# A two-layer transformer in float32: x, parameters and weights laid out by the host, x's operand halves made straight from h

**Profiler page.** How to read it: one execution, slowest core, us unless ns; L and a number is a source line. 1 busy time by engine, 2 the same in 40 slices (tenths; PEclk the granted TensorE clock), 3 DMA queues, 4 the chain that set the end, 5 groups by cost and what they waited for, 6 DMA issues and landing times.

```text
span 2063.5 us, 33605 instructions
## 1 busy us (share of the span) xinstructions
PE 2008.8 (97%) x11663; PEld 1757.6 (85%) x11663; DVE 1456.8 (71%) x1992; ACT 1016.0 (49%) x1226; POOL 193.7 (9%) x255
## 2 busy tenths in 40 slices
PE   7999999999999999999999789999999999999998
PEld 5787888888888888888898658888888888888887
DVE  7775577887887887555565777887787787765554
ACT  4455445555555555443444674555545545544343
POOL 4202121000000000101120122200000000001110
PEclk9999999999999999999999899999999999999998
DMA  5558266656656655566577305666656666666553
GB/s 187 147 184 214 92 185 201 186 176 197 196 177 201 185 179 191 187 204 191 188 216 244 113 27 181 196 190 189 190 180 184 201 190 183 196 187 191 190 189 111
DMA packets 192935, 372.30 MB, mean 180 GB/s; under 512 B 11455, under 2 KB 18876, under 8 KB 192860
## 3 DMA queue, kind: packets, MB, share of 16 engines
q1 hardware_dynamic: 190236, 360.45, 56.2%
q0 software_dynamic: 2624, 10.83, 2.1%
HBM read 362.84 MB, written 8.39 MB: 180 GB/s over the span
## 4 chain that ended last, share of the span: by engine, by line
PE 90%; DVE 3%; issue 1%; ACT 0%; DVEq 0%; ACTq 0%
PE ps L444 56%; PE ps L447 30%; PE ps L676 1%; PE ps L674 1%; DVE scores_sb L1276 1%; DVE probs L1305 1%; PE ps L475 1%; PE ps L474 1%; PE ps L473 1%; PE ps L637 0%; PE ps L683 0%; DVE w_lo L1089 0%; DVE q_nope L1224 0%; PE ps L761 0%; PE ps L685 0%
## 5 line engine op out<-in xcount | busy, mean ns | idle before, releaser
L1089 DVE TENSOR_TENSOR w_lo<-raw,w_hi 128x1024 fp32r<-128x1024 f32 (+1 forms) x682 | 829.1, 1230 | 514.5 <-ACT w_hi L820 491.5
L444 PE MATMUL ps<-op_in,w_hi 128*128 128x512 f32 x3248 | 1118.9, 392 | 7.1 <-DVE w_lo L1089 5.2
L820 ACT ACTIVATE w_hi<-raw 128x1024 fp32r<-128x1024 f32 (+1 forms) x682 | 714.9, 1054 | 814.9 <-PE ps L447 650.4
L447 PE MATMUL ps<-op_in,w_lo 128*128 128x256 f32 x3248 | 883.7, 282 | 0.0
L444 PEld LDWEIGHTS ps<-op_in,w_hi 128*128 128x128 f32 x3248 | 598.0, 188 | 121.4 <-issue 4.1
L447 PEld LDWEIGHTS ps<-op_in,w_lo 128*128 128x128 f32 x3248 | 615.3, 189 | 17.0
L444 PE MATMUL ps<-op_ffn,w_hi 128*128 128x512 f32 x1408 | 486.2, 390 | 0.0
L447 PE MATMUL ps<-op_ffn,w_lo 128*128 128x256 f32 x1408 | 391.8, 282 | 0.0
L444 PEld LDWEIGHTS ps<-op_ffn,w_hi 128*128 128x128 f32 x1408 | 262.2, 188 | 52.9
L447 PEld LDWEIGHTS ps<-op_ffn,w_lo 128*128 128x128 f32 x1408 | 266.1, 189 | 2.7
L1495 POOL TENSOR_TENSOR cg<-h 128x1024 f32 (+1 forms) x15 | 43.5, 2898 | 1500.1 <-DVE h L1345 1500.1
(11 more groups left out here) (184 smaller groups left out, 1246.9 us busy)
## 6 DMA issues: line engine op xcount, KB each, us to landing
raw<-ffn_w_in SPq DMA_DIRECT2D x352, 512.0 KB, 4.1
raw<-ffn_w_out SPq DMA_DIRECT2D x176, 512.0 KB, 4.6
raw<-swa_w_qkv SPq DMA_DIRECT2D x40, 512.0 KB, 4.4
raw<-mla_w_o SPq DMA_DIRECT2D x32, 512.0 KB, 4.6
raw<-swa_w_o SPq DMA_DIRECT2D x32, 512.0 KB, 4.4
raw<-mla_w_in SPq DMA_DIRECT2D x18, 512.0 KB, 4.3
raw<-mla_w_kvb SPq DMA_DIRECT2D x16, 512.0 KB, 3.8
raw<-mla_w_qb SPq DMA_DIRECT2D x16, 384.0 KB, 3.4
```

What stands on the lines that cost most here:

```text
L444: return mm(ps[:, bank, 0:2 * T], whi, op, start=start, stop=stop)
L447: return mm(ps[:, bank, 0:T], wlo, op[:, 0, :], start=False, stop=False)
L820: f(w_hi[s][:, 0:cols], raw[s][:, 0:cols], ACT.Copy).then_inc(hi_ready, 1)
L1089: v.tensor_tensor(w_lo[s][:, 0:cols], raw[s][:, 0:cols], w_hi[s][:, 0:cols].bitcast(F32), ALU.subtract).then_inc(lo_ready, 1)
```

**Starting point.**

| what | value |
|---|---|
| time, median of 3 runs | 2066.03 us (2065.89 to 2067.9) |
| span of the profiled execution | 2063.5 us |
| PE (TensorE matmuls) busy | 2008.8 us, 97% |
| DVE (VectorE) busy | 1456.8 us, 71% |
| ACT (ScalarE) busy | 1016.0 us, 49% |
| POOL (GpSimd) busy | 193.7 us, 9% |
| the chain that ended last | PE 90%, DVE 3%, issue 1% |
| mean granted TensorE clock | 0.992 |
| DMA moved | 372.30 MB, mean 180 GB/s, 192935 packets (192860 of them under 8 KB) |
| loading a weight chunk | 4.1 us in the median from issue to landing (ffn_w_in) |
| DVE `cv<-h,par` (the gains), x64 | 1152 ns each |

**Computes.**

```python
# D_MODEL 2048, SEQ 256, DEPTH 2, D_FF 5632; layer 0 mixes with _mla, layer 1 with _swa_sinks
def reference(x, positions, rel_bias, ...):
    h = x
    for i in range(DEPTH):
        a = _rmsnorm(h, norm_mix[i])          # a gain per feature, over the root mean square per token
        y = _mla(a, ...) if i == 0 else _swa_sinks(a, ...)
        h = h + y
        h = h + _conv_ffn(_rmsnorm(h, norm_ffn[i]), ffn_w_in[i], ffn_conv_w[i], ffn_conv_b[i], ffn_w_out[i])
    return _rmsnorm(h, final_norm)

def _mla(h, positions, w_in, g_q, g_kv, w_qb, w_kvb, w_o):
    lat = h @ w_in                            # [256, 2048] @ [2048, 1088]
    ...                                       # two latents with norms, rotary embedding, 16 heads, @ w_o
```

**Modification.** The host lays out x as `xt`, features on the partitions, and it is loaded straight into `h`. The parameters come transposed and are loaded into `par`. All weights come as one array in the order of the chunks, each chunk 128 rows of 4 KB, and the loads of SyncE become one loop. The transposes of x and of the parameters on TensorE and their copies on ScalarE go. ScalarE makes the high half from `h` with the gain as its scale, a tile at a time; VectorE makes the low half in one operation a tile, `h * gain - high`; the gains' multiplies and `cv` take no part in it. GpSimd's squares wait for the load of x in place of the copy.

```diff
             ph = PH["a_in"]
-            pe.wait_ge(par_ready, 1)
...
                     if g == 1 and c == 0:
                         pe.wait_ge(norm_root_taken, 1)
-                        pe.wait_ge(par_ready, 2)
...
-                    if g == 0 and c == 5:
-                        conv_parameters()
...
+            def x_tiles(q):
+                sp.dma_start(h[:, 4 * q:4 * q + 4, :], xt[:, 4 * q * T:4 * (q + 1) * T]).then_inc(x_in[q], 16)
+
+            def load(n, cols=CH):
                 s = n.mod(SLOTS)
                 if n.i is not None or n.c >= SLOTS:
                     sp.wait_ge(lo_ready, (n - (SLOTS - 1)).v)
-                sp.dma_start(raw[s][:, 0:tiles * cols].rearrange("p (k c) -> p k c", k=tiles),
-                             w[row:row + tiles * P, sl(col, cols)].rearrange("(k p) c -> p k c", p=P)
-                             ).then_inc(raw_full[s], 16)
+                sp.dma_start(raw[s][:, 0:cols], weights[sl(n.times(P), P), 0:cols]).then_inc(raw_full[s], 16)
+
+            sp.dma_start(par[:, 0:P], params[:, 0:P]).then_inc(par_in, 16)
+            x_tiles(0)
+            load(Lin(0))
+            x_tiles(1)
+            load(Lin(1))
+            x_tiles(2)
+            load(Lin(2))
+            x_tiles(3)
+            load(Lin(3))
+            sp.dma_start(ident[:, :], c_ident).then_inc(c_in, 16)
+            sp.dma_start(par[:, P:PC_END], params[:, P:PC_END]).then_inc(conv_in, 16)
...
+            repeat(sp, 0, (CHUNKS - rest) // SLOTS, lambda i: [load(Lin(rest + k, SLOTS, i)) for k in range(SLOTS)])
...
-            act.wait_ge(par_transposed, 1)
-            f(par[:, 0:PC_END0], ps[:, 0, 0:PC_END0], ACT.Copy).then_inc(par_ready, 1)
+            act.wait_ge(par_in, 16)
             for q in range(4):
-                for j in range(2):
-                    act.wait_ge(x_transposed, 2 * q + j + 1)
-                    f(h[:, 4 * q + 2 * j:4 * q + 2 * j + 2, :],
-                      ps[:, 4 + 2 * (q % 2) + j, :].rearrange("p (m t) -> p m t", m=2), ACT.Copy).then_inc(h_in, 1)
+                act.wait_ge(x_in[q], 16)
+                for m in range(4 * q, 4 * q + 4):
+                    z = f(op_in[:, m, 0, :], h[:, m, :], ACT.Copy, scale=par[:, PC_MIX + m:PC_MIX + m + 1])
+                z.then_inc(operand_hi, 1)
                 split(Lin(q))
-                op_high(Lin(OP0["x"] + q), op_in[:, 4 * q:4 * q + 4, 0, :])
...
-            dve.wait_ge(par_ready, 1)
+            dve.wait_ge(par_in, 16)
             for q in range(4):
-                dve.wait_ge(h_in, 2 * q + 2)
-                gains(Lin(q), lambda j: h[:, 4 * q + j, :], Lin(PC_MIX + 4 * q))
+                dve.wait_ge(x_in[q], 16)
+                dve.wait_ge(operand_hi, q + 1)
+                for m in range(4 * q, 4 * q + 4):
+                    z = v.scalar_tensor_tensor(op_in[:, m, 1, :], h[:, m, :], par[:, PC_MIX + m:PC_MIX + m + 1],
+                                               op_in[:, m, 0, :].bitcast(F32), ALU.mult, ALU.subtract)
+                z.then_inc(operand_lo, 1)
                 split(Lin(q))
-                operand(Lin(q), op_in, Lin(4 * q))
```

More of the change, by code:

```diff
@@ L165, in loop, with build @@
         self.n, self.at = n0 + (end - start) * per, None
-def build(nc, x, positions, rel_bias, small, conv_par, mla_w_in, mla_w_qb, mla_w_kvb, mla_w_o,
-          swa_w_qkv, swa_b_v, swa_sinks, swa_w_o, ffn_w_in, ffn_w_out, c_ident, c_rot, c_invf, c_mask,
+def build(nc, xt, positions, rel_bias, params, weights, swa_b_v, swa_sinks, c_ident, c_rot, c_invf, c_mask,
           c_onehot, out):
@@ L230, in build @@
     xr = place("xr", [P, 2, T], F32, ra + 22016)
-    xt = place("xt", [P, 2, T], F32, ra + 24064)
+    xc = place("xc", [P, 2, T], F32, ra + 24064)
     xk = place("xk", [P, T], F32, ra + 26112)
@@ L247, in build @@
     op_lat = place("op_lat", [P, 8, 2, T], F32R, r_o)
-    xin = place("xin", [P, 2, D], F32, rg)
-    praw = place("praw", [P, 7, P], F32, rg + 16384)
     onehot = place("onehot", [BUCKETS + 1, 384], F32, rg + 20480)
@@ L293, in build @@
         const_set = sem("const_set")
[L294 to L297, removed]
         bias_row_product = sem("bias_row_product")
@@ L360, in _ @@
         def _(sp):
-            sp.dma_start(ident[:, :], c_ident).then_inc(c_in, 16)
-            sp.dma_start(praw[0:PC_END0, 0, :], small).then_inc(par_in, 16)
-            def load(n, w, row, col, tiles=2, cols=COLS):
+            def x_tiles(q):
+                sp.dma_start(h[:, 4 * q:4 * q + 4, :], xt[:, 4 * q * T:4 * (q + 1) * T]).then_inc(x_in[q], 16)
+            def load(n, cols=CH):
                 s = n.mod(SLOTS)
@@ L386, in _ @@
[L386 to L402, removed]
@@ L403, in _ @@
[L403 to L423, removed]
@@ L424, in _ @@
-            stream(PH["b_out"], swa_w_o, KT, two_groups)
-            stream(PH["f1_in"], ffn_w_in[1], KT, gate_val)
-            stream(PH["f1_out"], ffn_w_out[1], FT, two_groups)
+                sp.dma_start(raw[s][:, 0:cols], weights[sl(n.times(P), P), 0:cols]).then_inc(raw_full[s], 16)
[6 more added lines that the diff above has]
+            load(Lin(2))
@@ new lines, in _ @@
+            x_tiles(3)
+            load(Lin(3))
+            sp.dma_start(ident[:, :], c_ident).then_inc(c_in, 16)
+            sp.dma_start(par[:, P:PC_END], params[:, P:PC_END]).then_inc(conv_in, 16)
+            sp.dma_start(rot[:, :], c_rot).then_inc(rope_in, 16)
+            sp.dma_start(invf[:, :], c_invf).then_inc(rope_in, 16)
+            sp.dma_start(posi[:, :], bass.AP(positions.tensor, 0, [[0, P], [1, T]])).then_inc(rope_in, 16)
+            sp.dma_start(onehot[:, :], c_onehot).then_inc(rope_in, 16)
@@ L428, in _ @@
+            sp.dma_start(relb[0:BUCKETS, :], rel_bias).then_inc(rope_in, 16)
+            for c in range(SLOTS, PH["a_q"].c0):
+                load(Lin(c))
+            for c in range(PH["a_q"].c0, PH["a_q"].c1):
+                load(Lin(c), 2 * QCOLS)
+            rest = PH["a_kv"].c0
+            repeat(sp, 0, (CHUNKS - rest) // SLOTS, lambda i: [load(Lin(rest + k, SLOTS, i)) for k in range(SLOTS)])
             for k in range(4):
@@ L548, in _ @@
             pe.wait_ge(banks_free, 2)
+            pe.wait_ge(c_in, 16)
             mm(ps[0:HEADS_B, 6, 0:384], relb[:, :], onehot[:, :], start=True, stop=True).then_inc(bias_row_product, 1)
@@ L835, in op_high @@
             def op_high(k, dst):
-                act.wait_ge(operand_in_cv, (k + 1).v)
+                act.wait_ge(operand_in_cv, (k - 3).v)
                 f(dst, cv[:, :, :], ACT.Copy).then_inc(operand_hi, 1)
@@ L865, in _ @@
                 split(Lin(c), CH if c < ph.n else 2 * QCOLS)
[L866 to L869, removed]
                 if c == 10:
@@ L1196, in _ @@
                 if c == 19:
-                    dve.wait_ge(operand_in_cv, OP0["lat"] + 1)
+                    dve.wait_ge(operand_in_cv, OP0["lat"] - 3)
                     over_rms(Lin(1), 4, cg[:, :, :], inv_rms).then_inc(lat_ready, 1)
@@ L1211, in rope_finish @@
             def rope_finish(r, bank, x, dst):
-                done(v.tensor_tensor(xt[:, 0, :], x, cos[:, :], ALU.mult))
+                done(v.tensor_tensor(xc[:, 0, :], x, cos[:, :], ALU.mult))
                 dve.wait_ge(rope_rotated, (r + 1).v)
-                v.tensor_tensor(xt[:, 1, :], ps[:, bank, 0:T], sin[:, :], ALU.mult).then_inc(rope_read, 1)
+                v.tensor_tensor(xc[:, 1, :], ps[:, bank, 0:T], sin[:, :], ALU.mult).then_inc(rope_read, 1)
                 done.sync()
                 dve.wait_ge(rope_read, (r + 1).v)
-                v.tensor_tensor(dst, xt[:, 0, :], xt[:, 1, :], ALU.add).then_inc(q_rope_ready, 1)
+                v.tensor_tensor(dst, xc[:, 0, :], xc[:, 1, :], ALU.add).then_inc(q_rope_ready, 1)
                 dve.wait_ge(q_rope_ready, (r + 1).v)
@@ L1420, in _ @@
             dve.wait_ge(const_set, 2)
-            dve.wait_ge(par_ready, 2)
+            dve.wait_ge(conv_in, 16)
             ffn_in(PH["f0_in"], 0, OP0["f0_in"])
@@ L1505, in _ @@
             for q in range(4):
-                pool.wait_ge(h_in, 2 * q + 2)
+                pool.wait_ge(x_in[q], 16)
                 squares(h[:, 4 * q:4 * q + 4, :], up[:, :, 0:T], sqa, q)
@@ L1670 @@
     from concourse.bass_utils import run_bass_kernel_spmd as run
-    shape = {
-        "x": (T, D), "positions": (1, T), "rel_bias": (BUCKETS, HEADS_B), "small": (PC_END0, P),
-        "conv_par": (PC_END - PC_CONVW, P), "mla_w_in": (D, 2 * RANK + 2 * ROPE),
-        "mla_w_qb": (RANK, HEADS_A * (NOPE + ROPE)), "mla_w_kvb": (RANK, HEADS_A * (NOPE + VDIM)),
-        "mla_w_o": (HEADS_A * VDIM, D), "swa_w_qkv": (D, QKV_B), "swa_b_v": (1, T),
-        "swa_sinks": (1, HEADS_B), "swa_w_o": (HEADS_B * DH, D),
-        "ffn_w_in": (2, D, 2 * FF), "ffn_w_out": (2, FF, D),
-    }
@@ L1680 @@
-    nc = bacc.Bacc("TRN2", target_bir_lowering=False, num_devices=1)
-    rows = lambda *names: np.concatenate([np.asarray(inputs[n]).reshape(-1, P) for n in names])
```

(55 more changed lines are left out.)

**Effect.** New time over old: 0.9973, so close to no change.

The changed kernel takes 2060.9 us (median of 11 runs, 2058.99 to 2063.52) beside 2066.5 us before: a ratio of 0.9973 with a 95% interval of 0.9965 to 0.998. It is faster, by 5.6 us, where I had forecast 14.

A forecast was written before the change was run, and what follows sets the result against it. TensorE was taken to bound the kernel, with only the opening able to give time: first group's end 51 - 36 = 15 us gained, less 1 us for the latents' norms, so 2066 - 14 = 2052 us, range 2046 to 2058 us.

The forecast's parts named there:

- forecast 14: Whole kernel: a gain of 15 us in the opening, less 1 us for what follows in the latents' norms.
- A quarter of the operand with its weight split: Opening, after the change: VectorE needs 1.9 + 1.2 = 3.1 us a quarter, so chunk 3 can start by 20 us.
- VectorE's four steps of a quarter: Opening, after the change: 0.48 us each; with a split of about 1.2 us the first quarter ends near 10.5 us.
- the first group of the first product: TensorE's first eight chunks after the change: 8 x 2.77 = 22.2 us plus 3 us allowed, ending near 36 us.
- ScalarE's four scaled copies of the first quarter: Opening, after x's first quarter lands at 5 to 6 us: an estimate of 0.4 us each, ending near 7.3 us.
- The transposes of the convolution's parameters: First group before the change: six transposes on TensorE add 1.5 us, priced from eight of x in 1.97 us.
- TensorE is the bound: From 400 to 900 us TensorE is busy all the time: 2885 matmuls, a chunk of 16 taking 2.77 us.
- the loads have slack: From 400 to 900 us, longer rows in the loads should be worth nothing.
- The 3 us that I allowed for slow matmuls at the start: First group after the change: 3 us on top of 22.2 us, for slow TensorE matmuls after the idle start.
- The end of the first group before: Kernel before: five chunks from 35.55 us end at 49.4 us; with 1.5 us of transposes, near 51 us.
- The rival that I had named: Second group: late loads or angle computation give the 15 us back and add 3, 2069 us; slower by over 0.2%: 0.02.

**Why the direction was right and the size was not.**

**Main cause.** The opening is paced by VectorE, and nearly all of VectorE's steps on x there are held up by one of GpSimd's operations, which square and sum x at the same time. The new operation, `h * gain - high` on a tile, takes 480 to 492 ns with GpSimd's squares left out and 476 to 2111 ns (median 860) in the changed kernel. A quarter of the operand with its weight split therefore cost 6.15 us (15.03 to 21.18 us) where I had forecast 3.1, against 6.9 us before. With GpSimd's squares of x left out and a constant put in place of their sum, the changed kernel took 2050.38 us in place of 2060.9, and the old one 2055.01 in place of 2067.11. That hidden cost stands in both kernels, and so the change gains about as little without it (4.6 us) as with it (5.6 us).

**The step that failed.** I priced VectorE's four steps of a quarter at 0.48 us each, from rows of a later stage in which GpSimd was nearly idle (6.92 us busy from 400 to 900 us), and the split at 1.2. In the first three quarters they took 4.29 to 4.56 us and 1.75. So the first group of the first product, which I had ending near 36 us, ended near 46.5. The old kernel's rows carried the waiting, the new kernel's estimate did not, and the difference went into the gain. For the kernel without squares my numbers were nearly right: I had forecast 10.5 us for the first product, 20 for chunk 3, 36 for the end of the group and 2052 us in all; measured were 12.02, 22.64, 37.1 and 2050.38. The warning was in the profile of before: the gain multiply of one tile averaged 1152 ns over its 64 uses and 1107 ns over the 16 of the opening, where a GpSimd operation stood beside it each time; with the squares left out, four of them take 1.14 us.

In the Trainium skill the page "SBUF — State Buffer" (section "SBUF: two separate sides") states as a rule how the two engines meet: a VectorE operation in a two-port mode, or with two inputs from SBUF against a GpSimd operation that reads SBUF, and the GpSimd operation take one shared port pair as an exclusive lock for the whole instruction. The trace of the changed kernel agrees: a step of 0.48 us began at 11.33 us, 0.13 us after a GpSimd multiply had begun, and ended at 13.44, 0.28 us after that multiply's end at 13.16. That it is this port pair is the page's account; the runs show that the stretching goes when the squares go. Which operation waits hangs on which began first: in the kernel before, a split that began at 20.40 us, just ahead of GpSimd's add at 20.41, took its usual 1.21 us, and the add 1.71 us; in the changed kernel, splits that began 0.12 us after an add took 1.75.

**TensorE's clock in the opening.** A smaller part came from the clock. In the profiled execution of the changed kernel VectorE had the split of chunk 3 ready 4.1 us earlier than before (31.39 and 35.49 us), but TensorE started the chunk only 3.58 us earlier. It was still at chunk 2, and from 28 to 32 us the mean of its granted clock was 0.57, most of the stretch at the lower level of 1.2 GHz; it had waited 3.19 us before that chunk. In the kernel before, the clock was lower in the same place (0.50 from 28 to 34 us), but it cost nothing, as TensorE then waited 1.39 us more for VectorE.

**ScalarE's table load.** I had forecast ScalarE's four scaled copies of the first quarter to be done near 7.3 us; they ended near 9.0, as x landed at 6.0 us and the 1.28 us table load came only then. In the old kernel it was over by 2 us. With a tiny operation put first, the load moved to 0.74 us and the first product from 15.26 to 12.68 us; the time was 2059.54 us, which its interval does not separate from 2060.9. The Trainium skill's page "ScalarE: Activation LUTs" (section "What ACT_TABLE_LOAD costs") gives 1283 ns for the load; the trace agrees.

**What brought the gain.** The layout of x, not the shorter way to the halves. With x and the parameters laid out by the host but the halves made in the old three steps, the kernel took 2061.54 us, 0.6 us more than the changed kernel and not separable from it. VectorE could start there when x landed (5.60 us in place of 9.13 behind transposes and copies), and its quarters followed each other in 6.9 us as before. In the changed kernel VectorE waited for ScalarE's high half and started at 9.14 us, and its shorter quarters of 6.15 us only made up for that: chunk 3 starts at 31.97 and 32.03 us. The transposes of the convolution's parameters held up TensorE for 0.84 us; I had 1.5 us, priced from x's eight transposes in 1.97 us, and these six took 0.91 us.

**What held.** TensorE is the bound, and the loads have slack: with rows of 4 KB the median landing of a chunk was 3.8 us beside 4.1 before (`ffn_w_in`), and from 400 to 900 us the same 2885 matmuls took the same 500 us. The second group starts at 48.06 us in place of 52.99, so most of the gain lies ahead of it. The 3 us that I allowed for slow matmuls at the start held: without the squares the eight chunks took 25.1 us, where the sum at the steady pace is 22.2. The end of the first group before was put near 51 us, and its last matmul starts at 50.71. The rival that I had named, late loads or a late angle computation, did not come: the wait ahead of the second group was 1.58 us, on the root as before.

**Given back in one execution.** In the profiled execution of the changed kernel, the lead of 4.93 us shrinks in two places: it is 3.71 us at a split that VectorE starts at 98.68 us (102.39 before), and 2.39 us at one that it starts at 135.63 us (138.02 before). These are rows of its windows view, with the granted clock third from the end, and then the kernel before's for the same work:

```profile
60.00:66.00 6.00, 4.71 (x17) 4.09 (x18) 5.13 (x6) 1.05 (x2) 1.16 (x2) 0.72 0.47 152
...
104.00:112.00 8.00, 8.00 (x38) 6.88 (x39) 6.32 (x10) 2.82 (x3) 0.00 (x0) 0.82 0.41 127
```

```profile
66.00:70.00 4.00, 3.79 (x21) 3.38 (x22) 3.75 (x4) 0.48 (x1) 0.16 (x1) 1.00 0.59 181
...
104.00:112.00 8.00, 5.74 (x33) 4.60 (x32) 7.36 (x14) 4.34 (x6) 0.00 (x0) 1.00 0.52 149
```

The clock fell to its lower level, 1.2 GHz, behind a wait of 1.86 us for GpSimd's sum, and a chunk from 61.64 to 66.16 us took 4.52 us, where the same chunk before took 2.97 at full clock behind a wait just as long. The spread of the 11 runs goes with the clock: the five whose mean granted clock was 0.994 or 0.995 took 2058.99 to 2060.64 us, the six at 0.992 took 2060.9 to 2063.52. Where in those runs the clock fell was not recorded, so that such drops make the spread is likely and not shown.

**What to carry to other kernels.**

Before taking an operation's duration from another stage, look at what GpSimd does in that stage and in yours: in this opening a VectorE step that began behind a GpSimd operation lasted until after that one's end. If the old rows contain such waiting, the new ones will too, and the saving has to be worked out in the same company. In an opening, load ScalarE's table while the first data is on its way, and expect a shorter chain of steps to gain little where it makes an engine that could have started wait for another one first. Whether the squares could be moved to where VectorE does not meet them was not tried; leaving them out was worth 10.5 us, and as an estimate moving them gives no more than that here.

**What the runs showed of the hardware that I had not expected.**

- VectorE and GpSimd fall into step: in the changed kernel most of VectorE's steps begin 0.13 us after a GpSimd operation and end 0.28 us after its end. Beside the squares, steps of 0.48 us took 0.86 to 0.96 us on GpSimd's adds and 2.11 us on its multiply of 1024. Taking GpSimd's squares of x away, 21 to 23 us of work on an engine that is busy for 9% of the span, gained 10.5 to 12 us.
- A table load of 1.28 us stood behind the wait for x (5.99 us) although nothing in it needs x; with an operation ahead that needs no x it stood at 0.74 us.
- After two waits that were alike (1.86 us for GpSimd's sum), TensorE's granted clock stayed at full level in one execution (66 us, before) and fell to 1.2 GHz in another (from 62.5 us, after): the mean of 0.72 from 60 to 66 us makes about 3.4 us at that level.
